# Modulating layer 1 inside experts 1 to 12, and another order for the last two tiles of the mixer

## What was changed

The modulation is cut in 12 parts of 512 columns, and experts 1 to 12 of layer 0 compute one each; the mixer computes none, and experts 13 to 15 none. Each engine's loop over the experts becomes two loops, one with and one without the modulation. In the mixer the work of the last two tiles is written out in another order on TensorE, ScalarE and VectorE: the router of the last latent tile moves in between the matmuls of the context tile's second half, and its logits come ahead of that half's residual; the counts of the last two latent tiles are spread around the context tile's logits. The branches for a mixer without attention, which are not used, go.

```diff
--- before.py
+++ after.py
@@ -184,7 +184,8 @@
         osm, at = sb("osm", [P, 2, 2, H], at)
         persistent_end = at
 
-        MB = SECT * P // E
+        MB = 4 * P
+        MOD_EXPERTS = SECT * P // MB
         wm, at = sb("ex_wm", [P, DC, MB], TOP_AT - 4 * (DC + 2) * MB)
         macc, at = sb("ex_macc", [P, 2, MB], at)
         assert at == TOP_AT
@@ -202,7 +203,6 @@
         assert at <= nc.sbuf_usable_end, at
         first_in = ctx.enter_context(nc.semaphore("first_in"))
         anti_in = ctx.enter_context(nc.semaphore("anti_in"))
-        wm0_in = ctx.enter_context(nc.semaphore("wm0_in"))
 
 
         xres = [nc.dram_tensor("xres_lat", (N_LAT, D), F32, kind="Internal").ap(),
@@ -1406,11 +1406,11 @@
                 dg, off = sb(f"mx_dg{layer}", [P, 2, 4, P], off)
                 lead = Lead("mx_lead", LEAD_TILES[0], off)
                 off = lead.end
-                assert off <= TOP_AT - 4 * (DC + 2) * MB, off
+                assert off <= TOP_AT, off
                 S = {}
                 for n in ("w_in wr_in rw_ok lb_mm lb_ok dg_ok bc_mm bc_ok oT_mm oT_ok mm_done x_half ssq_ok "
                           "rstd_ok xn_ok xT_mm h2_ok lg_mm lmax_ok lexp_ok aff_ok affT_mm af_ok dve_step pool_step "
-                          "oTl_ok xb_ok xu clear_ok mod_mm top_step " + LEAD_SEMS).split():
+                          "oTl_ok xb_ok xu clear_ok top_step " + LEAD_SEMS).split():
                     S[n] = sem(st, f"mx{layer}_" + n)
                 x_in_s = [sem(st, f"mx{layer}_x_in{i}") for i in range(2)]
                 x_out = [sem(st, f"mx{layer}_x_out{i}") for i in range(2)]
@@ -1447,8 +1447,6 @@
                             sp.wait_ge(S["xT_mm"], t + 1)
                             sp.wait_ge(x_out[t % 2], 16 * (t // 2 + 1))
                             sp.dma_start(xt[:, t % 2], rows(x_src, t + 2)).then_inc(x_in_s[t % 2], 16)
-                        if t == 1:
-                            sp.dma_start(wm[:], a["w_mod"][1].rearrange("(c p) n -> p c n", p=P)[:, :, 0:MB]).then_inc(wm0_in, 16)
                         if t == 3:
                             dst, src = ring_source(layer, 0, 0)
                             sp.dma_start(dst, src).then_inc(ring_in[0], 16)
@@ -1482,8 +1480,11 @@
                             for k, (x, y) in enumerate(((oTh, woh), (oTh, wol), (oTl, woh))):
                                 last = nc.tensor.matmul(bank[:, b, :], x[:, t % 2, c], y[:, c, b * 512:(b + 1) * 512],
                                                         start=(c == 0 and k == 0), stop=(c == H - 1 and k == 2))
-                            if router_t is not None:
+                            if router_t is not None and b == 0:
                                 router(router_t, c)
+                            elif router_t is not None and c >= H // 2:
+                                router(router_t, 2 * c - H)
+                                router(router_t, 2 * c - H + 1)
                         last.then_inc(S["mm_done"], 1)
 
                     def product_p(t, b):
@@ -1527,15 +1528,6 @@
                         nc.tensor.transpose(bank[0:m, 7, 0:P], ap[:, t % 2, 0:m], ident[:])
                         lead.turn(t).then_inc(S["affT_mm"], 1)
 
-                    def mod_first():
-
-                        pe.wait_ge(wm0_in, 16)
-                        for j in range(MB // P):
-                            for c in range(DC):
-                                last = nc.tensor.matmul(bank[:, 0, 2 * j:2 * j + 2], wm[:, c, j * P:(j + 1) * P], silu[:, :, c],
-                                                        start=(c == 0), stop=(c == DC - 1))
-                        last.then_inc(S["mod_mm"], 1)
-
                     def rows_mm(b):
 
                         if b >= 1:
@@ -1563,37 +1555,26 @@
                         bias_mm()
                         pe.wait_ge(S["w_in"], 16)
 
-                    for s in range(TT + 3):
-                        r = s - 2 if 2 <= s <= TT + 1 else None
-                        if s < TT:
-                            if attn:
-                                product_o(s, 0, r)
-                            else:
-                                product_p(s, 0)
-                        if s == TT + 1:
+                    for s in range(TT):
+                        product_o(s, 0, s - 2 if s >= 2 else None)
+                        if s + 1 < TT:
+                            turn_o(s + 1)
+                        if s == 0:
+                            rows_mm(1)
+                        else:
+                            turn_x(s - 1)
+                        if s >= 3:
                             turn_aff(s - 3)
-                        if r is not None and not (attn and s < TT):
-                            for c in range(DC):
-                                router(r, c)
-                        if attn and s + 1 < TT:
-                            turn_o(s + 1)
-                        if attn and s == 0:
-                            rows_mm(1)
-                        if 1 <= s <= TT:
-                            turn_x(s - 1)
-                        if s == TT + 1:
-                            mod_first()
-                            lead.pick(pe, S)
-                        elif s >= 3:
-                            turn_aff(s - 3)
-                        if s < TT:
-                            if attn:
-                                product_o(s, 1, None)
-                            else:
-                                product_p(s, 1)
-                        if attn and s == 0:
+                        product_o(s, 1, LT - 1 if s == LT else None)
+                        if s == 0:
                             bias_mm()
-
+                    turn_aff(LT - 2)
+                    turn_x(LT)
+                    turn_aff(LT - 1)
+                    for c in range(DC):
+                        router(LT, c)
+                    lead.pick(pe, S)
+                    turn_aff(LT)
                     lead.pick_ctx(pe, S)
 
                 @block.gpsimd
@@ -1652,33 +1633,48 @@
                     else:
                         for b in range(NB):
                             row_out(b)
-                    for s in range(TT + 2):
-                        if attn and s + 1 < TT:
+                    def soft(t):
+
+                        act.wait_ge(S["lmax_ok"], t + 1)
+                        nc.scalar.activation(sm[:, t % 2], lg[:, t % 2], ACT.Exp, bias=st1[:, t, 2:3],
+                                             accum_out=st1[:, t, 3:4]).then_inc(S["lexp_ok"], 1)
+
+                    def square(t):
+
+                        act.wait_ge(S["x_half"], 2 * t + 2)
+                        if t >= 2:
+                            act.wait_ge(xn_out[t % 2], 16 * (t // 2))
+                        nc.scalar.activation(xn[:, t % 2], xt[:, t % 2], ACT.Square, accum_out=st1[:, t, 0:1]
+                                             ).then_inc(S["ssq_ok"], 1)
+
+                    def normalise(t):
+
+                        act.wait_ge(S["ssq_ok"], t + 1)
+                        act.wait_ge(S["rstd_ok"], t + 1)
+                        nc.scalar.activation(xn[:, t % 2], xt[:, t % 2], ACT.Copy, scale=st1[:, t, 1:2]
+                                             ).then_inc(S["xn_ok"], 1)
+
+                    for s in range(TT):
+                        if s + 1 < TT:
                             oT_out(s + 1)
-                        if attn and s == 0:
+                        if s == 0:
                             row_out(1)
-                        if s == TT + 1:
+                        if s >= 2:
+                            soft(s - 2)
+                        if s >= 1:
+                            xT_out(s - 1)
+                        if s >= 3:
                             lead.row_out(act, S, s - 3)
-                        if s >= 2:
-                            t = s - 2
-                            act.wait_ge(S["lmax_ok"], t + 1)
-                            nc.scalar.activation(sm[:, t % 2], lg[:, t % 2], ACT.Exp, bias=st1[:, t, 2:3],
-                                                 accum_out=st1[:, t, 3:4]).then_inc(S["lexp_ok"], 1)
-                        if 1 <= s <= TT:
-                            xT_out(s - 1)
-                        if 3 <= s <= TT:
-                            lead.row_out(act, S, s - 3)
-                        if s < TT:
-
-                            act.wait_ge(S["x_half"], 2 * s + 2)
-                            if s >= 2:
-                                act.wait_ge(xn_out[s % 2], 16 * (s // 2))
-                            nc.scalar.activation(xn[:, s % 2], xt[:, s % 2], ACT.Square, accum_out=st1[:, s, 0:1]
-                                                 ).then_inc(S["ssq_ok"], 1)
-                            act.wait_ge(S["ssq_ok"], s + 1)
-                            act.wait_ge(S["rstd_ok"], s + 1)
```

(100 more changed lines are left out.)

## The program it belongs to

```python
def modulation(cvec, w, b):
    m = jax.nn.silu(cvec) @ w + b          # w: 1024 x 6144 for each layer
    return jnp.split(m, 6, axis=-1)

def expert_choice_ffn(h, w_router, w_gate, w_up, w_down):
    n, d = h.shape
    cap = EC_CAPACITY * n // N_EXPERTS
    aff = jax.nn.softmax((h @ w_router).astype(jnp.float32), axis=-1)
    g, idx = lax.top_k(aff.T, cap)
    xe = h[idx]
    hid = jax.nn.silu(jnp.einsum('ecd,edf->ecf', xe, w_gate)) * jnp.einsum('ecd,edf->ecf', xe, w_up)
    ye = jnp.einsum('ecf,efd->ecd', hid, w_down) * g[..., None].astype(h.dtype)
    return jnp.zeros_like(h).at[idx.reshape(-1)].add(ye.reshape(-1, d))

# layer 0, for latent (s) and context (p) tokens alike
xs = xs + gs1 * ms                          # ms: attention's output projection
hs = adaln(xs, norm2_g[l], ss2, cs2)
fs = expert_choice_ffn(hs, router_w[l], expert_w_gate[l], expert_w_up[l], expert_w_down[l])
xs = xs + gs2 * fs
```

## Where the time went without the edit

| | us |
|---|---|
| median of 3 runs | 3325.78 (3325.75 to 3327.29) |
| the profiled execution's own time | 3325.08 |
| its span | 3323.0 |
| PE busy (TensorE matmul) | 3156.2 (95%) |
| DVE busy (VectorE) | 1314.2 (40%) |
| DMA queue of the weights, share of 16 engines | 59.7% |

### One profiled run, no edit

The page is one execution under the profiler, slowest core; times in us unless marked ns, Lnnn a source line. Parts: engine busy times, 40 slices in busy tenths (PEclk is TensorE's granted clock), DMA queues, the critical chain, the costliest instruction groups (busy, mean ns, idle before and its releaser), DMA issues. The chain is left out here.

```text
span 3323.0 us, 57904 instructions
## 1 busy us (share of the span) xinstructions
PE 3156.2 (95%) x23722; PEld 3061.8 (92%) x23722; DVE 1314.2 (40%) x2889; ACT 816.9 (25%) x1961; POOL 286.2 (9%) x396
## 2 busy tenths in 40 slices
PE   6999999999989999999999997979999999999994
PEld 3999999997879999999999997879999999999994
DVE  5888888877563222232223224761000100010002
ACT  3455555564311111111111111601111111111111
POOL 2000000001101011000100011301110001000112
PEclk8999999999979999999999998979999999999997
DMA  6211211103488788887888787687788868886873
GB/s 228 60 56 55 56 53 54 55 27 128 159 288 305 269 291 314 301 301 264 306 308 303 268 290 156 195 285 256 259 291 286 277 234 291 291 284 234 273 256 127
DMA packets 427053, 725.62 MB, mean 218 GB/s; under 512 B 22277, under 2 KB 346278, under 8 KB 426822
## 3 DMA queue, kind: packets, MB, share of 16 engines
q1 hardware_dynamic: 411364, 685.14, 59.7%
q0 software_dynamic: 15200, 38.94, 5.0%
q10 hardware_dynamic: 386, 0.15, 0.0%
HBM read 675.91 MB, written 48.26 MB: 218 GB/s over the span
## 5 line engine op out<-in xcount | busy, mean ns | idle before, releaser
L1984 PE MATMUL bank<-ex_xT,ring 128*128 128x144 f32 x11264 | 1392.9, 287 | 16.5 <-DVE ex_xT L2068 8.4
L1984 PEld LDWEIGHTS bank<-ex_xT,ring 128*128 128x128 f32 x11264 | 1386.1, 191 | 24.3 <-issue 15.0
L2006 PE MATMUL bank<-ex_hid,ring 128*128 128x144 f32 x5632 | 699.9, 286 | 0.0
L2006 PEld LDWEIGHTS bank<-ex_hid,ring 128*128 128x128 f32 x5632 | 692.9, 190 | 0.1
L2121 DVE TENSOR_TENSOR ex_hid<-ex_ge,bank 128x432 f32<-128x432 f32 (+1 forms) x128 | 72.5, 566 | 1178.3 <-PE bank L1984 1178.3
L2034 ACT ACTIVATE ex_ge<-bank 128x432 f32<-128x432 f32 (+1 forms) x128 | 64.0, 500 | 1156.6 <-PE bank L1984 1156.6
L2042 ACT ACTIVATE ex_yT<-bank,modc 128x128 f32<-128x128 f32 x256 | 95.2, 372 | 750.7 <-PE bank L2006 750.7
L2138 DVE TENSOR_SCALAR ex_yeC<-bank,valC 128x128 f32<-128x128 f32 x32 | 11.2, 351 | 506.7 <-PE bank L2022 506.7
L730 PE MATMUL bank<-whh,hTh 128*128 128x384 f32 x576 | 201.2, 349 | 9.6 <-DVE whl L1105 8.0
L730 PE MATMUL bank<-whl,hTh 128*128 128x384 f32 x576 | 194.2, 337 | 0.0
L730 PE MATMUL bank<-whh,hTl 128*128 128x384 f32 x576 | 194.1, 337 | 0.0
(11 more groups left out here) (302 smaller groups left out, 2949.4 us busy)
## 6 DMA issues: line engine op xcount, KB each, us to landing
ring<-in_expert_w_gate SPq DMA_DIRECT2D x96, 1536.0 KB, 8.7
ring<-in_expert_w_up SPq DMA_DIRECT2D x96, 1536.0 KB, 12.3
ring<-in_expert_w_down SPq DMA_DIRECT2D x96, 1536.0 KB, 12.1
ring<-in_expert_w_gate SPq DMA_DIRECT2D x32, 1024.0 KB, 6.2
ring<-in_expert_w_up SPq DMA_DIRECT2D x32, 1024.0 KB, 8.7
ring<-in_expert_w_down SPq DMA_DIRECT2D x32, 1024.0 KB, 18.6
ex_wm<-in_w_mod SPq DMA_DIRECT2D x16, 1536.0 KB, 10.5
wmA<-in_w_mod SPq DMA_DIRECT2D x64, 256.0 KB
```

The costliest lines, as they stand in the source:

```text
L1984: last = nc.tensor.matmul(bank[:, banks[j % 2], f * CAP:(f + 1) * CAP], wv[:, c, f * P:(f + 1) * P], xT[:, c], start=(c == 0), stop=(c == ...
L2006: last = nc.tensor.matmul(bank[:, YB[m // 3], (m % 3) * CAP:(m % 3 + 1) * CAP], wv[:, q, m * P:(m + 1) * P], hid[:, f], start=(f == 0), st ...
```

## Timing with the edit

Run time stayed within half a per cent, up by 0.24%.

| | before | after |
|---|---|---|
| median, us | 3325.77 (10 runs, 3321.39 to 3327.29) | 3334.39 (10 runs, 3325.63 to 3336.84) |
| ratio to before | | 1.0024, 95% interval 1.0015 to 1.0034 |
| span of the profiled execution, us | 3323.0 | 3333.8 |

What follows compares the result with a forecast made beforehand. TensorE, busy without a gap, bounds layer 0's experts, and a serial chain to expert 0's gather bounds the mixer's end. 3325.8 - 7 (mixer) + 12 (experts' waits) = 3331 us, range 3325 to 3336.

Steps and rivals of the forecast that it cites:

- The main term: Layer 0's experts: VectorE's longer chain before the next expert's input makes TensorE wait about 1.0 us in 12 experts, +12 us.
- The three experts without modulation: Layer 0's experts freed of modulation: they had no wait to lose, so they give nothing back.
- The growth per operation: VectorE's chain per expert: about 0.2 us of each operation is fixed, the rest grows by a third, 1.0 us together.
- The mixer: 7 us: Mixer's end: without the modulation matmuls, picking follows the one-hots tile by tile and ends near 939, taking 7 us off.
- the later product of the context tile: Mixer's last two tiles: the new order brings one-hots perhaps 1 us earlier, the last tile's product about as much later.
- all of the 7 us on the path: Mixer's end to experts: the whole 7 us counts, since VectorE copies the picked indices before the gather is issued.
- The way to the other side: More chain slack or a larger fixed part: waits add only 4 us, mixer gives 9, time 3321 us; no separate chance.

## Looking back

### Why the prediction was right, and where a step missed

The forecast was 3331 us, a range of 3325 to 3336 and a change of +0.16%; 3334.39 us were measured, +0.24% as ratio of the runs. The main term held in cause and size, one step failed, and one term came out right by luck. Of the chances, 0.56 stood on a change within 0.2% and 0.32 on a slower kernel; what was measured lies a little beyond 0.2%, with an interval from 0.15% to 0.34%.

- **Main cause: VectorE's chain in the experts.** The forecast was that 512 columns instead of 384 lengthen VectorE's work ahead of the next expert's input by 1.0 us, that there is no slack, and that TensorE waits as long in each of 12 experts. The chain grew from 8.50 to 9.57 us, by 1.07 us, an expert with modulation from 67.97 to 69.04 us, by the same 1.07 us, and twelve waits of 0.9 us appeared that had not been there: 12 x 1.07 = 12.8 us. With the modulation's last part moved behind the next expert's input, while the larger loads and the two loops stayed, the waits vanished, the expert took 67.97 us again and the kernel 3323.95 us (ratio to before 0.9996, interval 0.9987 to 1.0005). This is the cause of the measured slowing.
- **The three experts without modulation.** They were to give nothing back; they took 67.75 us instead of 67.97, 0.2 us less each. Experts 1 to 15 together took 12.25 us longer.
- **The growth per operation.** The forecast took 0.2 us of each operation as fixed and the rest in proportion to the columns, which gave 1.0 us. From start to end the four multiply-adds grew from 2.32 to 2.86 us, the transpose from 0.98 to 1.25, the reduction from 0.95 to 1.22, 1.08 us in all; by these two widths the fixed part is 0.14 to 0.18 us. The Trainium skill, page "VectorE: DVE Perf Modes", section "The TRN2 errata — SBUF-src ops pay a fixed extra latency per instruction", says the same of the form for operations that read SBUF: a fixed cost for each instruction, so that larger operands lose less. The trace agrees: a third more columns made the four multiply-adds 23% longer.
- **The mixer: 7 us, right by luck.** The picking matmuls, which select expert 0's tokens, were to end 7 us earlier, all of it because the modulation leaves the mixer; the new order of the last two tiles was to bring nothing on balance. From the last latent tile's transposes to the end of the picking it took 24.81 instead of 31.72 us, 6.9 us less. With the old order of the two tiles and the modulation gone it took 26.36 us: 5.4 us are the modulation's, 1.55 us the order's. So two misses cancelled. The forecast had the picking end within a us of the last one-hot; at a granted clock of 0.50 (half of TensorE's full speed) it took 3.57 us and ended 2.2 us behind it (939.86 against 935.95 + 1.66 us). And the order's gain was not eaten up by the later product of the context tile.
- **The step that failed: all of the 7 us on the path.** Only 6.9 - 2.7 = 4.2 us reached the experts. The forecast had the gather of expert 0's tokens in the chain, but counted no change of its time. The experts' first work came 1.5 to 1.6 us behind the landing of the second gather in every profiled execution, so a slower gather counts in full. Before, the gathers were issued when the ring loads of the mixer's end (weights of expert 0) were nearly through (DMA share 0.41 from 946 to 951 us) and the second landed in 2.7 us. Now they were issued 6 us earlier, and the ring loads 2.8 us later, into full DMA engines (378 GB/s from 940 to 948 us); it took 5.4 us. With two of the four ring loads put off, the second gather landed in 2.8 us, and the experts' first transpose came 7.23 us behind the picking instead of 9.86. With the old order back and the modulation still gone the gather took 5.2 us, so the modulation's leaving is enough for the collision. The Trainium skill, page "DMA: Bandwidth & Descriptors", section "Issuing engines are not separate DMA queues", states that transfers started by SyncE and by GpSimd run on the same 16 DMA engines and interleave. The trace agrees: 5.4 against 2.8 us for the same gather with and without those loads beside it.
- **What was not forecast and is not the change's.** Another 0.9 us ahead of the reordered tiles and 1.3 us in layer 1's mixer, whose code is the same, lie in the profiled pair. Both stretches differ as much among runs whose code in them is the same: the first from 913.29 to 915.93 us in the four profiled executions of changed kernels (914.13 us before lies between), the second from 139.10 to 140.74 us, as told below. With all terms the sum of the profiled pair is closed: 0.9 - 6.9 + 2.7 + 0.3 + 12.25 + 1.3 + 0.2 = 10.8 us.
- **The way to the other side** (more slack in the chain, 4 us of waits) did not come: the chain's 1.07 us came out as 1.07 us for each expert, so the slack was nil.

### What to carry to other kernels

Where the busiest engine waits for a side engine once in each iteration, look in the timeline at what the side engine does between its trigger and what it delivers: work that nobody waits for should stand behind the delivery, and if there is no slack, whatever is added ahead of it is paid in full, once for each iteration. Work spread over fewer iterations with larger parts is not the same cost: here the twelve larger parts lost 12.8 us, while the three freed iterations gave back 0.7 us. And a step that comes earlier may meet transfers that it used to miss; ask of each gain what the next wait behind it is.

### What the runs showed of the hardware

Executions that run the same code differ by the moments at which TensorE's granted clock changes level. From the last transpose of layer 0's experts to the first of layer 1's, code that none of the kernels here changes, it took 139.42 us before and 140.74 us after. It took 139.18 us with the modulation's last part behind the next expert's input, 139.10 us with two ring loads issued later, and 140.53 us with the old order of the last two tiles. In that stretch the same 16 matmuls appear before and then after as

```profile
2078.12 2.01 PE L2265 MATMUL bank<-bands,pr_h 128*128 128x112 f32 x16 [1.15 <-ACT pr_pT L2385]
```

```profile
2087.44 3.73 PE L2267 MATMUL bank<-bands,pr_h 128*128 128x112 f32 x16 [1.15 <-ACT pr_pT L2387]
```

at a granted clock of 1.00 and of 0.50 (2.4 and 1.2 GHz): before, the clock had risen by then, and after it had not, though TensorE had done the same work in both since a wait of 16 us. In the mixer the clock fell at different moments: 16 router matmuls with the same code took 1.96 us at a granted clock of 1.00 in one execution and 3.60 us at 0.50 in another. Ten runs of the changed kernel spread over 11 us, and the fastest had the highest mean clock (3325.63 us at 0.976, against 3336.84 us at 0.970). A difference of 0.2% is better read from stretches of the trace between the same instructions than from one pair of whole times.
